# A gated MLP's down projection: one pass over 24 row tiles, or three phases with Strassen products on 256-token halves

**Profile.** One profiled execution on the slowest core, in us unless ns is written; L12 is line 12 of the kernel. 1 busy time (PEld: TensorE's weight loads), 2 busy tenths in 40 slices (PEclk: granted clock), 3 DMA queues, 4 the chain that ended last, 5 costly groups with the idle time before them and its releaser, 6 DMA issues.

```text
span 644.5 us, 8549 instructions
## 1 busy us (share of the span) xinstructions
PE 640.1 (99%) x2925; PEld 531.3 (82%) x2925; DVE 353.6 (55%) x503; ACT 297.8 (46%) x453; POOL 325.0 (50%) x240
## 2 busy tenths in 40 slices
PE   9999999999999999999999999999999999999997
PEld 7887788888888888888888888888888888888886
DVE  4682499978659777655555555555422222222734
ACT  6779944788745454333333333333322222224420
POOL 6673443642326557555555555555555555545430
PEclk9999999999999999999999999999999999999999
DMA  8652225640403333323222232222322222222201
GB/s 314 261 159 87 85 94 139 158 120 1 165 5 127 99 98 131 98 98 98 98 98 98 98 98 97 92 92 94 106 91 94 93 96 95 97 96 99 98 34 65
DMA packets 21480, 68.69 MB, mean 107 GB/s; under 512 B 2512, under 2 KB 3152, under 8 KB 21456
## 3 DMA queue, kind: packets, MB, share of 16 engines
q1 hardware_dynamic: 21168, 68.12, 32.0%
q10 hardware_dynamic: 288, 0.27, 0.1%
HBM read 62.74 MB, written 2.10 MB: 101 GB/s over the span
## 4 chain that ended last, share of the span: by engine, by line
PE 99%; DMA 1%; DVE 0%; issue 0%
PE bank L1151 30%; PE bank L1152 30%; PE bank L1153 30%; PE bank L1347 2%; PE bank L1333 1%; PE bank L1293 1%; PE bank L1197 1%; PE bank L1200 1%; PE bank L1205 1%; DMA lead<-in_lead_in 1%; PE bank L1263 1%; PE bank L1248 0%; PE bank L1314 0%; PE bank L1190 0%; PE bank L1290 0%; DVE fin L1122 0%
## 5 line engine op out<-in xcount | busy, mean ns | idle before, releaser
L383 POOL TENSOR_TENSOR wlo<-raw,whi 128x512 fp32r<-128x512 f32 x106 | 142.7, 1346 | 260.5 <-ACT whi L444 260.1
L444 ACT ACTIVATE whi<-raw 128x1024 fp32r<-128x1024 f32 x102 | 107.5, 1057 | 213.4 <-PE bank L1153 212.8
L1151 PE MATMUL bank<-uhi,whi 128*128 128x512 f32 x488 | 189.8, 389 | 0.0
L1152 PE MATMUL bank<-ulo,whi 128*128 128x512 f32 x488 | 189.8, 389 | 0.0
L1153 PE MATMUL bank<-uhi,wlo 128*128 128x512 f32 x488 | 189.8, 389 | 0.0
L384 POOL TENSOR_TENSOR wlo<-raw,whi 128x512 fp32r<-128x512 f32 x106 | 163.1, 1539 | 0.0
L1151 PEld LDWEIGHTS bank<-uhi,whi 128*128 128x128 f32 x488 | 91.6, 188 | 19.2
L1152 PEld LDWEIGHTS bank<-ulo,whi 128*128 128x128 f32 x488 | 91.6, 188 | 19.1
L1153 PEld LDWEIGHTS bank<-uhi,wlo 128*128 128x128 f32 x488 | 91.6, 188 | 18.8
L1069 DVE SCALAR_TENSOR_TENSOR tmp<-tmp,vec 128x511 f32<-128x511 f32 (+1 forms) x48 | 64.7, 1347 | 27.7 <-ACT tmp L690 24.7
L1151 PE MATMUL bank<-acthi,whi 128*128 128x512 f32 x192 | 74.7, 389 | 0.0
(11 more groups left out here) (215 smaller groups left out, 806.0 us busy)
## 6 DMA issues: line engine op xcount, KB each, us to landing
raw<-in_weights SPq DMA_DIRECT2D x106, 512.0 KB, 3.3
res<-in_x_t SPq DMA_DIRECT2D x8, 256.0 KB, 5.6
xtok<-in_x SPq DMA_DIRECT2D x4, 512.0 KB, 8.7
raw<-in_weights SPq DMA_DIRECT2D x7, 256.0 KB, 6.6
out<-fin SPq DMA_DIRECT2D x7, 256.0 KB, 2.0
k_more<-kT SPq DMA_DIRECT2D x6, 256.0 KB, 4.9
kT<-kT SPq DMA_DIRECT2D x3, 256.0 KB, 4.2
ptok<-in_p_t SPq DMA_DIRECT2D x1, 512.0 KB, 3.4
```

What stands on the lines that cost most here:

```text
L383: nc.gpsimd.tensor_tensor(wlo[s][:, 0:CW // 2], raw[s][:, 0:CW // 2], whi[s][:, 0:CW // 2].bitcast(F32), ALU.subtract)
L444: nc.scalar.activation(whi[s][:, :], raw[s][:, :], ACT.Copy).then_inc(w_hi, 1)
L1151: mm(o, ahi, bhi, start=start, stop=False)
L1152: mm(o, ahi, blo, start=False, stop=False)
```

**Starting point.**

| | before |
|---|---|
| time, median of three runs | 646.7 us |
| span of the profiled execution | 644.5 us |
| TensorE busy (matmuls) | 640.1 us, 2925 matmuls |
| TensorE weight loads busy | 531.3 us |
| VectorE busy | 353.6 us (55%) |
| ScalarE busy | 297.8 us (46%) |
| GpSimd busy | 325.0 us (50%) |
| chain that ended last | PE 99%, DMA 1% |
| granted TensorE clock, mean | 1.000 |

**Task.**

```python
D_MODEL, SEQ, D_FF = 1024, 512, 3072
...
    u = rmsnorm(h, ln_ffn[i])
    g_up, v_up = jnp.split(u @ w_up[i], 2, axis=-1)
    g_up = causal_dwconv(g_up, ffn_conv_w[i], ffn_conv_b[i])
    h = h + (jax.nn.gelu(g_up) * v_up) @ w_down[i]
    gate = jax.nn.sigmoid(rmsnorm(h, ln_ple[i]) @ w_ple_gate[i])
    h = h + gate * (p[i].astype(h.dtype) @ w_ple_proj[i])
```

**Change tried.** The MLP is cut into three phases. A phase makes eight activation tiles (four pairs) and then does the part of the down projection that uses them. That part is Strassen's scheme with blocks of 256 tokens, 128 output channels, and 256 rows: seven products of sums of activation blocks with sums of weight blocks stand in for eight plain ones. A chunk of down weights holds four blocks for a pair of output tiles; VectorE and GpSimd form five sums of these blocks, ScalarE rounds them and GpSimd subtracts all low parts. VectorE also forms five sums of activation blocks for each pair of tiles, and at the end of each pair of output tiles in each phase it adds the seven products from PSUM into `res` by six operations. There are 24 down chunks before and after; each takes 24 matmuls of 512 columns before and 42 of 256 columns after. The rolled loops of the MLP are written out.

```diff
...
+DOWN = [(0, 0), (1, 0), (0, 1), (1, 1), (2, 0), (2, 1), (3, 0), (3, 1)]
+HALF = T // 2
+B11, B22, T6, T7, T4, T3, T1 = range(7)
...
+            def first_sum(n):
+
+                c = down_chunk(n)
+                s, quarter = c % RING, raw[c % RING][:, :].rearrange("p (b w) -> p b w", w=HALF)
+                pool.wait_ge(raw_in[s], 16 * (c // RING))
+                if n >= RING:
+                    pool.wait_ge(x_low[n % RING], 16 * (n // RING))
+                nc.gpsimd.tensor_tensor(ws[n % RING][:, 4, :], quarter[:, 2, :], quarter[:, 3, :], ALU.add).then_inc(s1_ok, 1)
+
+            def down_low(n):
+
+                s = down_chunk(n) % RING
+                pool.wait_ge(d_hi, 3 * n + 1)
+                nc.gpsimd.tensor_tensor(wlo[s][:, 0:CW // 2], raw[s][:, CW // 2:CW], whi[s][:, 0:CW // 2].bitcast(F32),
+                                        ALU.subtract).then_inc(d_lo, 1)
+                pool.wait_ge(d_hi, 3 * n + 2)
+                nc.gpsimd.tensor_tensor(wlo[s][:, CW // 2:CW], ws[n % RING][:, 0:2, :].rearrange("p b w -> p (b w)"),
+                                        whi[s][:, CW // 2:CW].bitcast(F32), ALU.subtract).then_inc(d_lo, 1)
+                pool.wait_ge(d_hi, 3 * n + 3)
+                nc.gpsimd.tensor_tensor(xlo[s][:, :], ws[n % RING][:, 2:5, :].rearrange("p b w -> p (b w)"), xhi[s][:, :].bitcast(F32),
+                                        ALU.subtract).then_inc(x_low[s], 16)
+
+            for ph in range(PHASES):
+                for i in range(16):
+                    if i == 14:
+                        first_sum(KD * ph)
+                    c = C_UP + ph * PH_CHUNKS + i
+                    lo_part(c, c % RING)
+                for i in range(KD):
+                    if i < KD - 1:
+                        first_sum(KD * ph + i + 1)
+                    down_low(KD * ph + i)
+            for c in range(C_PP, N_CHUNKS):
...
+            def act_pair(pair):
+
+                act.wait_ge(f_prod, 2 * pair + 2)
+                act.wait_ge(chunk_done, C_UP + pair // PH_PAIRS * PH_CHUNKS)
+                nc.scalar.activation(ahi[:, pair % PH_PAIRS, 0:2, :], yq[:, 0:4:3, :], ACT.Copy).then_inc(act_hi, 1)
+                act.wait_ge(t_ok, 3 * (pair + 1))
+                nc.scalar.activation(ahi[:, pair % PH_PAIRS, 2:7, :], ts[:, :, :], ACT.Copy).then_inc(act_hi, 1)
+
+            def down_high(n):
+
+                c = down_chunk(n)
+                s, sums = c % RING, ws[n % RING][:, :, :].rearrange("p b w -> p (b w)")
+                act.wait_ge(raw_in[s], 16 * (c // RING))
+                act.wait_ge(chunk_done, c - (RING - 1))
+                nc.scalar.activation(whi[s][:, 0:CW // 2], raw[s][:, CW // 2:CW], ACT.Copy).then_inc(d_hi, 1)
+                act.wait_ge(w_sum, 2 * n + 1)
+                nc.scalar.activation(whi[s][:, CW // 2:CW], sums[:, 0:2 * HALF], ACT.Copy).then_inc(d_hi, 1)
+                act.wait_ge(w_sum, 2 * n + 2)
+                act.wait_ge(s1_ok, n + 1)
+                nc.scalar.activation(xhi[s][:, :], sums[:, 2 * HALF:5 * HALF], ACT.Copy).then_inc(d_hi, 1)
...
+            def norm_ple(j):
+
+                act.wait_ge(d_step, 6 * (4 * (PHASES - 1) + j + 1))
+                for m in (2 * j, 2 * j + 1):
+                    nc.scalar.activation(uhi[:, m, :], res[:, m, :], ACT.Copy,
+                                         scale=vec[:, V_LN_PLE + m:V_LN_PLE + m + 1]).then_inc(u_hi, 1)
+                    act.wait_ge(acc_ok, KD + m - 1)
+                    nc.scalar.activation(tmp[:, 2 + m % 2, :], res[:, m, :], ACT.Square).then_inc(sqr, 1)
...
+                for i in range(KD):
+                    high(down_chunk(ph * KD + i) + RING)
+                    if ph == PHASES - 1:
+                        if i == 3:
+                            norm_ple(0)
+                        elif i == 4:
+                            norm_ple(1)
...
+            def pair_sums(pair):
+
+                dve.wait_ge(f_prod, 2 * pair + 2)
+                if pair:
+                    dve.wait_ge(act_lo, 2 * pair)
+                V.tensor_tensor(ts[:, 0:2, :], yq[:, 0:4:2, :], yq[:, 1:4:2, :], ALU.add).then_inc(t_ok, 1)
+                V.tensor_tensor(ts[:, 2:4, :], yq[:, 0:2, :], yq[:, 2:4, :], ALU.subtract).then_inc(t_ok, 1)
+                V.tensor_tensor(ts[:, 4, :], yq[:, 0, :], yq[:, 3, :], ALU.add).then_inc(t_ok, 1)
+
+            def low_plain(pair):
+
+                dve.wait_ge(act_hi, 2 * pair + 1)
+                V.tensor_tensor(alo[:, pair % PH_PAIRS, 0:2, :], yq[:, 0:4:3, :], ahi[:, pair % PH_PAIRS, 0:2, :].bitcast(F32),
+                                ALU.subtract).then_inc(act_lo, 1)
+
+            def low_sums(pair):
+
+                dve.wait_ge(act_hi, 2 * pair + 2)
+                dve.wait_ge(t_ok, 3 * (pair + 1))
+                V.tensor_tensor(alo[:, pair % PH_PAIRS, 2:7, :], ts[:, :, :], ahi[:, pair % PH_PAIRS, 2:7, :].bitcast(F32),
+                                ALU.subtract).then_inc(act_lo, 1)
+
+            def weight_sums_1(n):
+
+                c = down_chunk(n)
+                s, quarter = c % RING, raw[c % RING][:, :].rearrange("p (b w) -> p b w", w=HALF)
+                dve.wait_ge(raw_in[s], 16 * (c // RING))
+                if n >= RING:
+                    dve.wait_ge(d_lo, 2 * (n - RING + 1))
+                    dve.wait_ge(x_low[n % RING], 16 * (n // RING))
+                V.tensor_tensor(ws[n % RING][:, 0:2, :], quarter[:, 0:2, :], quarter[:, 2:4, :], ALU.subtract).then_inc(w_sum, 1)
+
+            def weight_sums_2(n):
+
+                quarter = raw[down_chunk(n) % RING][:, :].rearrange("p (b w) -> p b w", w=HALF)
+                V.tensor_tensor(ws[n % RING][:, 2:4, :], quarter[:, 0:2, :], quarter[:, 3:1:-1, :], ALU.add).then_inc(w_sum, 1)
+
+            def combine(n):
+
+                j = n % 4
+                r = res[:, 2 * j:2 * j + 2, :].rearrange("p m (h w) -> p (m h) w", w=HALF)
+                b0, b1, b2, b3 = SETS[j % 2]
+                dve.wait_ge(chunk_done, down_chunk(n // 4 * KD + DOWN.index((j, 1))) + 1)
+
+                def add(k, at_, src, op):
+                    if k >= 2:
+                        dve.wait_ge(d_step, 6 * n + k)
+                    return V.tensor_tensor(r[:, at_, :], r[:, at_, :], src, op).then_inc(d_step, 1)
+
+                def both(b, half):
+                    return cell[:, 2 * b + half, :].unsqueeze(1).to_broadcast([P, 2, HALF])
+
+                corners = slice(0, 4, 3)
+                add(0, slice(1, 3), cell[:, 2 * b0 + 1:2 * b1 + 1:2 * (b1 - b0) - 1, :], ALU.add)
+                add(1, corners, both(b3, 0), ALU.add)
+                add(2, slice(0, 3, 2), both(b1, 1), ALU.subtract)
+                add(3, slice(1, 4, 2), cell[:, 2 * b0:2 * b0 + 2, :], ALU.add)
+                add(4, corners, cell[:, 2 * b2:2 * b2 + 2, :], ALU.add)
+                add(5, corners, cell[:, 2 * b0:2 * b1 + 1:2 * (b1 - b0), :], ALU.subtract)
+
+            def finish_ple(j):
+
+                for m in (2 * j, 2 * j + 1):
+                    dve.wait_ge(u_hi, 2 * KD + m + 1)
+                    V.scalar_tensor_tensor(ulo[:, m, :], res[:, m, :], vec[:, V_LN_PLE + m:V_LN_PLE + m + 1],
+                                           uhi[:, m, :].bitcast(F32), ALU.mult, ALU.subtract).then_inc(u_lo, 1)
+                    dve.wait_ge(sqr, KD + m + 1)
+                    dve.wait_ge(acc_ok, KD + m)
+                    V.tensor_tensor(acc[:, :], acc[:, :], tmp[:, 2 + m % 2, :], ALU.add).then_inc(acc_ok, 1)
+
+            dve.wait_ge(acc_ok, KD)
+            for ph in range(PHASES):
+                n0 = ph * KD
+                for p in range(PH_PAIRS):
+                    pair = ph * PH_PAIRS + p
+                    f = 2 * pair
+                    last = p == PH_PAIRS - 1
+                    up_gate(f)
+                    if p:
+                        low_sums(pair - 1)
+                    up_conv(f)
+                    up_value(f)
+                    up_product(f)
+                    if p >= 2:
+                        weight_sums_1(n0 + 2 * p - 4)
+                        weight_sums_2(n0 + 2 * p - 4)
+                    up_gate(f + 1)
+                    up_conv(f + 1)
+                    if p >= 2:
+                        weight_sums_1(n0 + 2 * p - 3)
+                        weight_sums_2(n0 + 2 * p - 3)
+                    up_value(f + 1)
+                    up_product(f + 1)
+                    pair_sums(pair)
+                    low_plain(pair)
+                weight_sums_1(n0 + 4)
+                low_sums(pair)
+                weight_sums_2(n0 + 4)
+                if ph == PHASES - 1:
+                    V.memset(acc[:, :], 0.0).then_inc(lru_step, 1)
+                    dve.wait_ge(lru_step, n_step[0] + 1)
+                weight_sums_1(n0 + 5)
+                weight_sums_2(n0 + 5)
+                combine(4 * ph)
+                weight_sums_1(n0 + 6)
+                weight_sums_2(n0 + 6)
+                combine(4 * ph + 1)
```

(216 more changed lines are left out.)

25 lines of the change are left out of this document (14 added, 11 removed).

**After the run.** Run time went up by 3.8%.

The changed kernel takes 671.8 us (median of four runs, 671.47 to 673.58) against 647.06 us before (median of four); the ratio is 1.0381, 95% interval 1.0356 to 1.0406. It is 25 us slower. The profiled execution's span grew from 644.5 to 669.7 us, by 25.2 us.

The account below looks back on a forecast made before the run. TensorE was taken to bound the kernel where the change acts. 646.7 - 10 (cheaper matmuls) + 3 (1 us of stall in each of three phases) + 4 (the end) = 643.7 us; predicted 643.5 us, range 638.5 to 651.

Parts of the forecast that it names:

- The cheaper matmuls: Down projection: 576 x 0.227 = 131 us becomes 1008 x 0.12 = 121 us, about 10 us off the path.
- GpSimd's own time: Down chunks: GpSimd's 6.2 us each against TensorE's 5.0, covered by four ring buffers and its idle half of the up stage.
- the sum: The forecast's total: 646.7 - 10 + 3 + 4 = 643.7 us.
- VectorE behind the last up chunk: End of each phase's up stage: about 10 us of VectorE work against TensorE's 10.1; 1 us allowed in each of three phases.
- the forecast's list: VectorE behind a phase's last up chunk: value scaling, product, three sums, two subtractions for the last pair, some 8 x 512 elements.
- the upper price of 1.2 us: VectorE behind the last up chunk: upper end of 0.7 to 1.2 us per 512; 1.2 is for two operands from memory.
- The end: After the last down chunk: six combining operations, 4.1 us, precede preparing the last four tiles; projections hide part, 4 us allowed.
- The rival: MLP: VectorE and GpSimd slow each other, TensorE stands 5 us per phase and at the end, 657 us; slower: chance 0.18.

**Why the prediction was wrong.**

The prediction was 643.5 us, 638.5 to 651; the kernel takes 671.8 us. The main cause, shown on the chip: GpSimd's subtractions of the weights' low parts run beside VectorE's work on the last activation pair of each phase, both read two operands from SBUF, and they take turns. VectorE delivers the activations' low parts 16.4 us behind the phase's last up-projection chunk (18.2 us in the first phase) instead of about 7. TensorE, which needs them after 10.1 us, stands about 6.5 us in each of three phases and then runs at half clock for a while. With GpSimd's subtractions cut to eight columns in the second and third phase, and nothing else changed, the kernel took 652.1 us, and the down projection of the second phase fell from 48.8 to 40.3 us without any stall.

**The cheaper matmuls: right.** Forecast: 131 us of down projection become 121 us, because matmuls of 256 columns start 0.12 us apart. Measured: without stalls, in the kernel with the narrowed subtractions, one phase's down projection takes 40.31 us for 336 matmuls, so three take 121 us against 130.6. Each of these matmuls loads its own weights, and this still hid behind the matmuls.

**GpSimd's own time: right.** Forecast: its 6.2 us per down chunk against TensorE's 5.0 are covered by the ring of weight buffers. TensorE waited for no weights in any phase. What the sum missed is that GpSimd's work, though never awaited itself, is paid by VectorE.

**VectorE behind the last up chunk: the step that failed.** Forecast: about 10 us for 8 x 512 elements at 0.7 to 1.2 us per 512, against 10.1 us that TensorE can fill; with a late start, 1 us of stall per phase. Measured: 6.3 to 6.5 us of stall per phase, and 1.4 us more in the first. In the second phase the result came after 16.4 us, of three parts. The start was 4.0 us late (5.8 in the first phase), because VectorE's operations in the last two pairs, weight sums and convolutions, are stretched by GpSimd in the same way. A weight sum that the program puts ahead of the awaited subtraction, and that the forecast's list left out, took 1.1 us. The seven operations of the list took 11.3 us, 1.4 us per 512 elements. So of the 5.4 us by which the result came later than 10 us of work and 1 us of late start allow, 3.0 us are the start, 1.1 us the weight sum, and 1.3 us the price of the seven. Behind all three stands the price beside a GpSimd that never pauses: the upper price of 1.2 us came from a kernel in which GpSimd was half idle, and here most operations of 512 elements with two SBUF operands took 1.1 to 1.8 us and one 2.3. With GpSimd's subtractions narrowed VectorE began 0.3 us late and needed 6.4 us for all eight. With VectorE's weight sums cut to eight columns instead, the start was only 1.0 us late, but 2.3 us of stall per phase remained and the kernel took 658.75 us.

**The clock: not in the forecast at all.** Behind each long stall matmuls of 256 columns start 0.21 us apart instead of 0.12. By the starts this costs 5.6 us in the down projection and 2.9 us in the projection after the last. With 48 spare matmuls in each of the three stalls the clock stayed at 1.00 there and the kernel took 665.9 us, 5.9 us less.

**The end: mis-sized.** Forecast: 4 us, because the combining of the last products comes before the preparation of the last tiles. That combining ran beside the next projection, and TensorE did not wait for it. What it waited for, 3.9 us, was VectorE's low parts of the per-layer embedding (`pTlo`), which VectorE's program puts behind an earlier combining and eight operations of the next normalisation; with 2.9 us of half clock behind the wait the end cost 7 us. With GpSimd's low parts narrowed this wait was 1.2 us, but a later one of 2.0 us, for ScalarE, appeared, again with half clock behind it, so that the end was not cured by it.

**The rival: right in kind, too small.** The way to slower that the prediction named was this one, VectorE and GpSimd slowing each other, VectorE falling behind in the last pairs, 5 us of stall per phase and 5 us at the end, 657 us. It had the cause and the place. But "slower" got a chance of 0.18, the gaps between starts of matmuls came to 25.3 us instead of 20, and 8.5 us of half clock were left out.

The Trainium skill, "SBUF — State Buffer", section "Who interferes with whom", says that a VectorE instruction with two SBUF inputs contends with a GpSimd instruction that reads SBUF; the same page of the Trainium skill, section "Summary: rules for kernel authors", says that the second of the two to issue is blocked until the first is done. The traces agree: an eight-column VectorE sum took 1.78 us beside GpSimd and ended 0.02 us behind GpSimd's operation, and VectorE's operations with a PSUM operand kept 0.68 us. By that rule the price of VectorE's work was to be read as a number of turns, each with a GpSimd operation in it, and not as elements.

What stays open: no run keeps all the work and spreads it so that the two engines do not meet, so that the gain of 9.6 us from the cheaper matmuls was seen only in stretches and not as a faster kernel. With the weight sums and GpSimd's low parts both narrowed in the second and third phase the kernel took 651.75 us, and its whole first phase still holds 10.3 us of stall and half clock (50.63 against 40.31 us); without these it would take about 641.4 us, an estimate, and of a kernel that leaves out part of the work.

**What to carry to other kernels.**

Before giving GpSimd more work "because it is idle", look for VectorE operations of two SBUF operands in the same stretch and price each of them at GpSimd's operation plus its own, also when it is tiny. That is an upper estimate: a turn of 512 elements each took 1.70 us here, where the two operations alone take 1.30 and 0.68 us. A row from a stretch with GpSimd half idle is too cheap. The price also falls on the work ahead of the border, so count how late the engine will start there. Judge an added stage by the one result that the busiest engine awaits at its border, against the work that it has left to do there. A stall of several us on TensorE has a price beyond its length, as the clock behind it shows.

**What the runs showed of the hardware that was not expected.**

- VectorE's time beside GpSimd does not go by elements: 512 elements took 0.68 to 0.69 us alone and up to 1.78 us (once per phase 2.3) beside GpSimd, eight elements per partition took 0.15 us alone and 1.78 us beside it. GpSimd pays too: its 512-column subtraction took 1.30 us with VectorE elsewhere and about 1.74 us in turns with it.
- A gap of 1.4 us on TensorE, in the first phase, left the clock at full speed (starts 0.12 us apart behind it), one of 6.4 us did not (0.21 us). With the weight sums narrowed, two gaps of 2.3 us left the granted clock at 1.00, and a third of 2.3 us, at the end of the down projection, had 0.50 behind it: the length of a gap alone does not tell. Matmuls whose result nobody reads kept the clock up (1.00 in all three phases).
- Matmuls of 256 columns with a weight load each ran at 0.12 us over 336 in sequence, though a single load shows as 0.19 us of busy time or more in the profile.
